# Last head's value stores waited for inside the attention block; first gate weights loaded and first squares made in the projection block

**Trace summary.** The page is one execution under the profiler, slowest core; times in us unless marked ns, Lnnn a source line. Parts: engine busy times, 40 slices in busy tenths (PEclk is TensorE's granted clock), DMA queues, the critical chain, the costliest instruction groups (busy, mean ns, idle before and its releaser), DMA issues. The chain is left out here.

```text
span 1406.2 us, 24173 instructions
## 1 busy us (share of the span) xinstructions
PE 1139.3 (81%) x9100; PEld 854.4 (61%) x9100; DVE 571.3 (41%) x1014; ACT 463.5 (33%) x885; POOL 249.8 (18%) x290
## 2 busy tenths in 40 slices
PE   6989996898999994468786875999559989999930
PEld 6989996687778883346464654777344444445410
DVE  5312011564545463887878743111432112222231
ACT  8020111554535344566666743112101001111121
POOL 4200000000000002232323214221011212222241
PEclk9999998899999997696979797999759999999975
DMA  6323012102121203998989838722144898988478
GB/s 191 93 61 88 4 32 62 62 32 92 47 91 47 91 33 119 355 328 291 319 292 316 291 109 296 260 90 95 33 165 104 253 288 266 278 275 250 110 156 196
DMA packets 161699, 230.59 MB, mean 164 GB/s; under 512 B 15921, under 2 KB 104498, under 8 KB 161522
## 3 DMA queue, kind: packets, MB, share of 16 engines
q1 hardware_dynamic: 144962, 174.20, 37.7%
q0 software_dynamic: 13568, 49.03, 13.3%
q10 hardware_dynamic: 3072, 6.03, 1.1%
HBM read 184.13 MB, written 49.55 MB: 166 GB/s over the span
## 5 line engine op out<-in xcount | busy, mean ns | idle before, releaser
L2237 PE MATMUL ps<-ring,e_xgT 128*128 x400 | 182.8, 611 | 10.1 <-SPq L2158 8.9
L2237 PEld LDWEIGHTS ps<-ring,e_xgT 128*128 128x128 f32 x400 | 76.5, 197 | 99.1 <-issue 99.1
L634 PE MATMUL ps<-xh,a_wh 128*128 128x384 f32 (+1 forms) x288 | 100.5, 349 | 6.3 <-ACT a_ro L793 3.3
L634 PE MATMUL ps<-xl,a_wh 128*128 128x384 f32 (+1 forms) x288 | 96.6, 335 | 0.0
L634 PE MATMUL ps<-xh,a_wl 128*128 128x384 f32 (+1 forms) x288 | 96.2, 334 | 0.0
L2189 POOL DMA_INDIRECT y_rows<-e_oE,slot_to x32 | 50.6, 1580 | 255.1 <-issue 204.5
L2269 PE MATMUL ps<-ring,e_hT 128*128 x200 | 90.0, 593 | 1.0 <-DVE e_oE L2338 1.0
L2331 DVE TENSOR_TENSOR e_hid<-e_sg,ps 128x256 f32<-128x256 f32 x32 | 13.5, 421 | 181.4 <-ACT e_sg L2296 181.4
L348 PE MATMUL ps<-p_wvh,xh 128*128 128x256 f32 (+1 forms) x288 | 81.1, 282 | 0.4 <-POOL xl L302 0.4
L348 PE MATMUL ps<-p_wvl,xh 128*128 128x256 f32 (+1 forms) x288 | 80.4, 279 | 0.0
L348 PE MATMUL ps<-p_wvh,xl 128*128 128x256 f32 (+1 forms) x288 | 80.3, 279 | 0.0
(11 more groups left out here) (360 smaller groups left out, 2398.4 us busy)
## 6 DMA issues: line engine op xcount, KB each, us to landing
d_K<-in_cache_k SPq DMA_DIRECT2D x128, 256.0 KB, 4.1
d_V<-in_cache_v SPq DMA_DIRECT2D x128, 256.0 KB, 5.3
ring<-in_w_gate SPq DMA_DIRECT2D x16, 1024.0 KB, 7.7
ring<-in_w_up SPq DMA_DIRECT2D x16, 1024.0 KB, 12.0
ring<-in_w_down SPq DMA_DIRECT2D x16, 1024.0 KB, 14.8
zT<-a_zs POOLq DMA_DIRECT2D x12, 544.0 KB, 3.0
a_w<-in_w_in SPq DMA_DIRECT2D x12, 512.0 KB, 3.8
y_rows<-ring SPq DMA_DIRECT2D x10, 512.0 KB, 2.8
```

Of the source, the lines that this page charges most:

```text
L634: ins = pe.matmul(m.ps[:, 7, 0:w0], left[:, n, k, :], right[:, k, c0:c0 + w0], start=(k == 0 and j == 0), stop=(k == KD - 1 and j == 2))
L2237: ins = pe.matmul(m.ps[:, 2 + u, :], xgT[:, u, k, :], up_k[:, bass.ds(r * KD + k, 1), :].squeeze(1), start=(k == 0), stop=(k == KD - 1))
```

**Old kernel.**

| what | value |
|---|---|
| median of three runs | 1406.6 us (1398.05, 1406.60, 1407.43) |
| the profiled execution, its own time and its span | 1407.78 us, 1406.2 us |
| TensorE busy over the span | 1139.3 us (81%) |
| VectorE, ScalarE, GpSimd busy | 571.3, 463.5, 249.8 us |
| mean granted TensorE clock | 0.887 of full speed |
| projection block's last TensorE work ends, attention's first begins | about 231 us, 243.17 us |

**Computes.**

```python
xn = _rms(x, norm1_w)
zq, zk, zv, hq, hf, hi, hg = _split_proj(xn, w_in)      # one matmul, 7 parts
q = _rms(zq.reshape(B, T, DA_HEADS, 2, DA_HEAD_DIM), qn_w) * (DA_HEAD_DIM ** -0.5)
k = _rms(zk.reshape(B, T, DA_HEADS, 2, DA_HEAD_DIM), kn_w)
v = zv.reshape(B, T, DA_HEADS, 2 * DA_HEAD_DIM)         # v is an output too
...
s = jnp.einsum("bqhmd,bshmd->bhmqs", qblk, k)           # causal, softmax, per half
a = p[:, :, 0] - lam * p[:, :, 1]
o = jnp.einsum("bhqs,bshe->bqhe", a, v)
```

**Patch.** GpSimd's loop now stores only three heads and waits for those. The last head's four stores are issued by two engines (two each on GpSimd and SyncE) and nobody waits for them in the projection block; SyncE waits for them in the attention block, before it loads `v`. The weights of head 0's first attention unit are loaded, and head 0's squares made, in the projection block, into tiles that now outlive it. To make room, `v` and `oT` of attention use the memory of `vs`, and two of the four token buffers and the scratch tile of the norm use that of the new tiles. ScalarE's table load at the start of attention is dropped.

```diff
@@ build
+                m.vs = early.enter_context(nc.sbuf_tensor("vs", [128, TILES, 256], F32))
+                m.sq = early.enter_context(nc.sbuf_tensor("sq", [128, TOK], F32))
+                m.sk = early.enter_context(nc.sbuf_tensor("sk", [128, TOK], F32))
+                m.aw = early.enter_context(nc.sbuf_tensor("aw", [128, KD, 128], F32))
...
@@ project_phase
-        xb = sb("n_xb", [128, XB, D])
-        junk = sb("n_junk", [128, D])
+        xb2 = sb("n_xb", [128, 2, D])
+        xb = [xb2[:, 0, :], xb2[:, 1, :], m.sk[:, 0:D], m.aw[:, :, :].rearrange("p k n -> p (k n)")]
+        junk = m.sq
...
@@ project_phase, sync: after its loop over the heads
+            sp.dma_start(m.aw[:, :, :], w_in_d[:, :, FIRST_Z:FIRST_Z + 128]).then_inc(m.aw_in, 16)
+            sp.wait_ge(v_read, HEADS * TILES + 2)
+            sp.dma_start(vsm[HEADS - 1, :, :], vs[0:NS, NT, 0:128]).then_inc(m.v_rest, 16)
+            sp.dma_start(zi[HEADS - 1, :, :, :], vs[:, 0:NT, 128:256]).then_inc(m.v_rest, 16)
@@ project_phase, gpsimd
-            with pool.Fori(0, HEADS) as t:
+            with pool.Fori(0, HEADS - 1) as t:
                 pool.wait_ge(v_read, t * TILES + TILES + 2)
...
                 pool.wait_ge(v_stored, t * 64 + 64)
                 pool.sem_inc(v_left, 1)
+            pool.wait_ge(v_read, HEADS * TILES + 2)
+            pool.dma_start(vp[HEADS - 1, :, :, :], vs[:, 0:NT, 0:128]).then_inc(v_stored, 16)
+            pool.dma_start(m.zi[HEADS - 1, SEQ:TOK, :], vs[0:NS, NT, 128:256]).then_inc(v_stored, 16)
@@ project_phase, scalar: after its loop over the heads
+            act.wait_ge(z_read, 2 + NC)
+            for n, s in enumerate((m.sq, m.sk)):
+                act.activation(s[:, :], (m.mixA, m.mixH)[n][:, 0, :], ACT.Square)
@@ attention_phase
-        v = sb("a_v", [128, NT, 128])
+        vs_flat = m.vs[:, :, :].rearrange("p t e -> p (t e)")
+        v = vs_flat[:, 0:SEQ].rearrange("p (t e) -> p t e", t=NT)
+        oT = vs_flat[:, SEQ:2 * SEQ]
...
@@ attention_phase, sync
-            load_w(0, 0)
+            sp.wait_ge(m.aw_in, 16)
+            sp.sem_inc(w_in, 16)
+            sp.wait_ge(m.v_stored, HEADS * 64 - 32)
+            sp.wait_ge(m.v_rest, 32)
+            sp.sem_inc(sp_gate, 1)
@@ attention_phase, scalar
-            load_ln_exp(nc, act)
...
-            squares(0)
+            act.sem_inc(squared[0], 1)
+            act.sem_inc(squared[1], 1)
             round_w(0, 0)
             norms(0)
```

More of the change, by code:

```diff
@@ L134, in build @@
                 m.xl = early.enter_context(nc.sbuf_tensor("xl", [128, KD, TOK], F32R))
+                m.vs = early.enter_context(nc.sbuf_tensor("vs", [128, TILES, 256], F32))
+                m.sq = early.enter_context(nc.sbuf_tensor("sq", [128, TOK], F32))
+                m.sk = early.enter_context(nc.sbuf_tensor("sk", [128, TOK], F32))
+                m.aw = early.enter_context(nc.sbuf_tensor("aw", [128, KD, 128], F32))
+                m.aw_in, m.v_rest = (early.enter_context(nc.semaphore(n)) for n in ("aw_in", "v_rest"))
                 project_phase(nc, a, out, m)
@@ L193, in project_phase @@
     FIRST_V = (1024, 2560)
+    FIRST_Z = 1536
     NC = len(FIRST)
@@ L213, in project_phase @@
         wvh, wvl = sb("p_wvh", [128, KD, 256], F32R), sb("p_wvl", [128, KD, 256], F32R)
-        vs = sb("p_vs", [128, TILES, 256])
+        vs = m.vs
         x_in = [sem(f"n_x_in{u}") for u in range(XB)]
@@ L232, in project_phase @@
         xp = a.x_prompt[0, :, :].rearrange("(t p) d -> t p d", p=128)
+        vp = out.v_prompt[0, 0, :, :, :].rearrange("(t p) h e -> h p t e", p=128)
+        vsm = out.v_sample[0, :, :, :, :].rearrange("b t h e -> h (b t) e")
+        zi = m.zi[:, 0:SEQ, :].rearrange("h (t p) e -> h p t e", p=128)
         SMALL = [(m.n2w[:, :], a.norm2_w[0, :].rearrange("(c p) -> p c", p=128)),
@@ L249, in load @@
                 src = xp[t, :, :] if t < NT else a.x_sample.rearrange("b t d -> (b t) d")
-                sp.dma_start(xb[0:rows(t), t % XB, :], src).then_inc(x_in[t % XB], 16)
+                sp.dma_start(xb[t % XB][0:rows(t), :], src).then_inc(x_in[t % XB], 16)
             def load_w(t, n):
@@ L303, in _ @@
                                    ALU.subtract).then_inc(split, 1)
-            vp = out.v_prompt[0, 0, :, :, :].rearrange("(t p) h e -> h p t e", p=128)
-            vsm = out.v_sample[0, :, :, :, :].rearrange("b t h e -> h (b t) e")
-            zi = m.zi[:, 0:SEQ, :].rearrange("h (t p) e -> h p t e", p=128)
-            with pool.Fori(0, HEADS) as t:
+            with pool.Fori(0, HEADS - 1) as t:
                 pool.wait_ge(v_read, t * TILES + TILES + 2)
@@ L383, in scale_tile @@
                 act.wait_ge(x_in[b], t // XB * 16 + 16)
-                step(act.activation(junk[0:n, :], xb[0:n, b, :], ACT.Square, accum_out=ss[0:n, u:u + 1]))
+                step(act.activation(junk[0:n, 0:D], xb[b][0:n, :], ACT.Square, accum_out=ss[0:n, u:u + 1]))
                 step.wait()
@@ L391, in scale_tile @@
                     act.wait_ge(transposed, (t - 1) * 2)
-                act.activation(xs[0:n, u, :], xb[0:n, b, :], ACT.Copy, scale=rs[0:n, u:u + 1]).then_inc(xs_ready, 1)
+                act.activation(xs[0:n, u, :], xb[b][0:n, :], ACT.Copy, scale=rs[0:n, u:u + 1]).then_inc(xs_ready, 1)
             def round_w(t, n):
@@ L515, in attention_phase @@
         sb, sem = scope(nc, ctx)
-        sq, sk, rq, rk, qT, kT = (sb(f"a_{n}", [128, TOK]) for n in ("sq", "sk", "rq", "rk", "qT", "kT"))
-        v = sb("a_v", [128, NT, 128])
+        sq, sk, w = m.sq, m.sk, m.aw
+        rq, rk, qT, kT = (sb(f"a_{n}", [128, TOK]) for n in ("rq", "rk", "qT", "kT"))
+        vs_flat = m.vs[:, :, :].rearrange("p t e -> p (t e)")
+        v = vs_flat[:, 0:SEQ].rearrange("p (t e) -> p t e", t=NT)
+        oT = vs_flat[:, SEQ:2 * SEQ]
         kt = sb("a_kt", [128, TILES, 128])
@@ L521, in attention_phase @@
         AT = sb("a_AT", [128, SEQ])
-        oT = sb("a_oT", [128, SEQ])
         so = sb("a_so", [128, SEQ])
@@ L527, in attention_phase @@
         r = sb("a_r", [128, 2])
-        w = sb("a_w", [128, KD, 128])
         wh, wl = sb("a_wh", [128, NZ, KD, 128], F32R), sb("a_wl", [128, NZ, KD, 128], F32R)
```

**Effect.** The edit saved 0.83% of the run time.

The changed kernel took 1394.75 us (median of 19 runs, 1386.61 to 1407.78) against 1407.83 us for the kernel before (19 runs, 1398.05 to 1413.53): a ratio of 0.9917, 95% interval 0.9893 to 0.9942, which is about 11.7 us. The ratio is estimated over the runs without the one slow run of the changed kernel (1407.78 us) and is not the quotient of the two medians, 0.9907. Both ratios lie within 1% of the time before.

The account below looks back on a forecast made before the run. The prediction put TensorE's 12.19 us idle at the projection-attention boundary on the path, held by GpSimd's stores. It summed 8.1 + 1.7 = 9.8 us, took 9 us off the median and forecast 1397.6 us, range 1391 to 1403 us.

Parts of the forecast that it names:

- the sum of 9.8 us: Projection-attention boundary: TensorE's means starting 8.1 us earlier plus 1.7 us from full-clock query means; 9 us taken off the median.
- That GpSimd would leave the projection block once its two stores were issued, 8.1 us of gain: End of projection block: GpSimd issues two stores, leaves at about 233.7 us; TensorE starts its means 8.1 us earlier.
- The 1.4 us allowed for the change of block: Projection to attention: 1.4 us estimated for crossing, from the 240.72 us start and stores landing near 239.3 us.
- making the squares early: Start of attention: squares already made while ScalarE is idle, so TensorE starts its means at about 235.1 us.
- That TensorE would return before its clock falls, 1.7 us: Attention's query means: TensorE back just before 236 us, so they probably cost 1.9 us, not 3.63; 1.7 us gained.
- That the rest of the change lies off the path: Attention: v's reload lands near 244 us, well before first use at 250 us; removed instructions otherwise off the path.
- The first failed step: End of projection block: GpSimd's two issues last 0.91 and 0.54 us, then it leaves; means start 8.1 us earlier.

**Why the forecast time held though two of its terms did not.**

The forecast was 1397.6 us, within 1391 to 1403 us; 1394.75 us was measured. The time held, in part by luck: two steps of the sum failed, and the sum of 9.8 us was more than twice the 3.8 us that the change is shown to give, all of it at the boundary between the projection and the attention block.

- **That GpSimd would leave the projection block once its two stores were issued, 8.1 us of gain: wrong.** The forecast took the durations of its issue rows, 0.91 and 0.54 us, for the time until it could leave. In the changed kernel its drain, the instruction with which it ends the block, runs 6.3 us, to 235.7 us, past the landing of its stores at 235.1 us; all engines cross at 235.9 us. The main cause of what the change did at the boundary is thus a shorter wait, not a removed one: TensorE's gap went from 12.19 to 8.00 us. With all four stores on SyncE the gap was 5.21 us and the crossing came while the last store was still on its way, which shows that GpSimd's stores held the block. The 1.4 us allowed for the change of block were too few as well: in the kernel before the last store landed at 238.6 us (issued at 234.53, 4.1 us on the way) and not near 239.3, and ScalarE began attention at 240.72 us, 2.1 us later.
- **What the 4.2 us consist of.** With only the last head's stores shared by GpSimd and SyncE and waited for in attention, the gap was 10.40 us, 1.8 us less: the last of GpSimd's stores landed 0.8 us sooner after the last value copy, and the block ended 0.6 us after that landing and no longer 1.6 us, as the wait and the drain no longer follow one another. With only the first weights loaded and the first squares made early it was 9.82 us, 2.4 us less: the table load, the squares and their wait lay between ScalarE's entry at 240.72 us and the means at 243.17 us. That making the squares early would save this was forecast rightly.
- **That TensorE would return before its clock falls, 1.7 us: wrong.** In the kernel before the clock stood at 1.00 until 236 us, 5.1 us after the last value matmul; the forecast took that time for fixed. In the changed kernel it fell 2.3 us after the last value matmul, at 230.5 us, and with a gap of only 5.21 us it had again fallen, 2.8 us after; in the third trace of the kernel before it fell 2.3 us after. Over all eight traces it fell 2.3 to 5.1 us after, so a return at 235.1 us, 4.1 us after, was not sure of the full clock. The query means, forecast at 1.9 us by a row of the key means that shows 1.99, cost 4.00 us (3.63 before). From the end of the value matmuls to the query scaling the path is 18.5 us before (249.49 - 230.99) and 14.7 us after (242.89 - 228.21): 3.8 us gained in all. Two more traces of the kernel before give 18.4 and 18.8 us, a second one of the changed kernel 14.7 us.
- **That the rest of the change lies off the path: right.** The reload of v was issued at 236.51 us and landed 4.6 us later, well before its first use at 253.38 us.
- **Why the time still fitted.** Two timings of the changed kernel against the kernel before differ: the first showed 11.7 us (ratio 0.9917, 0.9893 to 0.9942), the second 4.8 us (0.9966, 0.9933 to 0.9999); the kernel before against itself gave 1.0005. The boundary accounts for 3.8 us, with which the second timing agrees. By these 3.8 us alone the time would have been about 1404.0 us, above the forecast's range (1402.8 us, at its upper edge, from the 1406.6 us that the forecast started from). The 8 us more of the first are not shown to belong to the change: the decode block alone, whose code is the same, took 285.9 us in one trace of the changed kernel and 295.0 us in the next. Whether some of them do belong to it stays open.

The Trainium skill, "Perfetto Trace Analysis", section "DMA Instruction — SWDGE (GPSIMD)", says that the profile's end of a DMA issued by GpSimd is when the last of its processors has generated descriptors, not when the data have moved. The trace agrees: the row of the large store ends 0.92 us after its start, and its data landed 5.6 us after that start. The first failed step read the end of such rows as the time from which GpSimd is free to leave.

**What to carry to other kernels.**

Here taking a wait out of the program did not take it out of the block: look at the drain of each engine at the block's end, and give the last stores to the engine whose drain does not wait, here SyncE (0.13 to 0.37 us against 6.3 us of GpSimd). Then count its issues too: two small stores behind large ones cost it 1.4 and 1.3 us. And when a trace differs most where the code is the same, take a second trace of the same kernel before explaining it.

**What the runs showed of the hardware that was not expected.**

- GpSimd's drain took 6.30, 6.31 and 6.29 us with two stores just issued, and 1.38 us where they had landed. Other drains of GpSimd speak for a wait for the landing. At the end of the attention block one store is in flight and the drain takes 3.5 us; it ends 0.7 us after that store's landing in each of the eight traces. At the end of the last block it takes 8.4 to 8.8 us: the last data land 5.8 to 6.1 us after their issue, and the drain ends 2.65 us after the landing in each of the eight. At the end of the projection block it ended 0.6 us after it in the three traces with stores in flight. What the engine does in that rest is not shown. The Trainium skill, "DMA: Bandwidth & Descriptors", section "SWDGE vs HWDGE vs iDMA", has GpSimd's descriptors computed in software and those of SyncE made by hardware; no run here shows that this is why the two drains, 6.3 and 0.13 us, differ.
- The clock's fall is no fixed delay after the last matmul: 2.3 us in the first trace after, 2.8 us with all stores on SyncE, and in two traces of the kernel before 5.1 and 2.3 us (worked out from the share of full clock in stretches of 1 us).
- The decode block, whose code is the same in all these kernels, varies from 285.9 to 296.8 us, with the mean granted clock at 0.83 in the two shortest and 0.79 to 0.80 in the others.
